# A hybrid attention block on eight cores: the products on zeros at its start are taken out

## The chip, the cores and the metric

The kernel runs on all eight NeuronCores of one Trainium2 chip, in two dies of four (cores 0 to 3 and 4 to 7). Every core runs the same program on its own rows, with no traffic between the cores. The metric is the device time of the slowest core, in microseconds.

## The reference

One layer of a decoder trunk, in float32, for 1024 tokens of width 1024. The part that matters here comes first:

```
h    = rmsnorm(x, g_mix)
proj = einsum('bsd,de->bse', h, w_in)     # q, k, v of 3 dilation groups, sliding-window q, k, v, two gates
A    = dilated attention, mixed per head by softmax of the log-sum-exp
B    = sliding-window attention with sinks
x   += (sigmoid(gA) * (A @ W_a) + sigmoid(gB) * (B @ W_b)) @ W_out
x   += cross attention to 256 memory tokens
x   += relu(rmsnorm(x) @ W1)^2 @ W2
out  = rmsnorm(x)
```

None of it has a product on zeros: those in the kernel write to a bank that nothing reads.

## The kernel before

Each core owns 128 tokens (every fourth of one half of the sequence). It also computes keys and values of five tiles of 128 near tokens and of one tile of past ones. All weights, 85 chunks of 128 x 2048 float32, stream through every core in one fixed order, into a ring of raw buffers. ScalarE rounds a chunk to its high part `w_hi`, and VectorE subtracts to get the low part `w_lo`. The activations are split in the same way. A product is then three matmuls: high by high, high activation by low weight, low activation by high weight.

The order of all work on each engine is written out by hand, and semaphores tie the engines together.

**The start.** SP issues the loads: the first block of features (`x_feat[0]`, 128 x 640), then the first quarter of weight chunk 0 (512 columns, semaphore `first_in`), `x_feat[1]`, the other three quarters of chunk 0, more features, chunk 1 and so on (lines 319 to 332). ScalarE writes `act_hi` for a block of features (line 412) and the high parts of chunk 0 in three pieces (`first_hi_part`, line 379: first quarter, second quarter, the second half). VectorE writes the low parts (lines 741 and 805).

**TensorE, lines 1226 to 1258.** It waits for the zeros, which GpSimd writes behind the ones (lines 364 and 365), and runs six products of 128 x 128 by 128 x 448 zeros into bank 7. It waits for the first quarter of raw weights (`first_in`) and runs one more, of 288 columns. Then come six steps over the first two weight chunks. In step k it goes over five tiles of near tokens three times, 15 matmuls of 512 columns: `act_hi` by `w_hi` (line 1247), `act_hi` by `w_lo` (line 1250), `act_lo` by `w_hi` (line 1253). Step 0 needs the first quarter of chunk 0, step 1 the second quarter, steps 2 and 3 the second half, steps 4 and 5 the first half of chunk 1. Behind step 0 stands the pause, two products of 192 columns of zeros (`PAUSE`, line 1256). Each float32 product on zeros shows as two instructions in the trace, and a product of the split parts as one.

Behind the six steps come the last two steps tile by tile, and among them the sums of the squares of each token (`token_sums`, line 1262), which are matmuls against a column of ones. From there on TensorE works through the rest of the weight chunks in order, up to the last chunk of the second MLP weight (line 1650). A short tail of VectorE and ScalarE work normalises the result, and two transfers write it out.

The zeros lie in the region of SBUF that later holds a tile of the memory tokens.

Of the kernel before, what the change touches and what calls it, by code (L numbers as in the profile page):

```python
# [21 lines left out]
F32 = mybir.dt.float32  # L22
# [6 lines left out]
P = 128  # L29
# [4 lines left out]
D = 1024  # L34
# [16 lines left out]
NEAR = 5  # L51
# [14 lines left out]
VX = (41, 46, 47, 48)  # L66
W_CO, MLP = 49, 53
N_CHUNK = 85
WARM, WARM_COLS = 6, 448
FILL, FILL_COLS = 1, 288  # L70

PAUSE, PAUSE_COLS = (2,), 192
FIRST_TURNS = 6
SUMS_FIRST = 4
CW = 2048
# [72 lines left out]
def hybrid_block(nc, x_turned, x_own, mem, pos, weights, g_mix, g_mem, g_cross, g_mlp, g_final, gate_bias, sink_rows,  # L148
                 dil_mask, swa_mask, freq, identity, out):
    ctx = ExitStack()  # L150
    with ctx:
        def sb(name, *shape, dt=F32, stack=ctx):
            return stack.enter_context(nc.sbuf_tensor(name, [P, *shape], dt))

        def sem(name):
            return ctx.enter_context(nc.semaphore(name))

        def overlay(name, words, *layouts):

            made = []  # L160
            for layout in layouts:
                with ExitStack() as st:
                    made.append([sb(n, *shape, dt=dt, stack=st) for n, dt, *shape in layout])
            sb(name, words)
            return made
# [31 lines left out]
        k2T, k3T, v2, v3, qT, qsT, gates, at_hi, at_lo, bt_hi, bt_lo = strided  # L197
        raw = raw + raw_extra
        _, hT_hi, hT_lo = hidden_t
        own_hi, own_lo = sb("own_hi", KD, P, dt=F32R), sb("own_lo", KD, P, dt=F32R)  # L200
        (past_hi, past_lo), (mem_hi,), raw_past = overlay(
# [4 lines left out]
            [("rope_a", F32, NCOL), ("rope_b", F32, NCOL), ("rot0", F32, NCOL), ("rot1", F32, NCOL)],  # L206
            [("mem_lo", F32R, KD, MEM)], [("raw11", F32, CW)])
        rot = [rot0, rot1]
        (zeros,), (mem_tile,), (ks_rot,), (x_res,) = overlay(
            "region_x", D, [("zeros", F32, P + WARM_COLS)], [("mem_tile", F32, D)], [("ks_rot", F32, NEAR, P)],  # L210
            [("x_res", F32, D)])
        (k1T, v1), (kx, vx), x_feat_near, raw_near = overlay(
            "region_near", 2 * NEAR * NCOL, [("k1T", F32, 4, NEAR_TOKENS), ("v1", F32, NEAR, NCOL)],
# [2 lines left out]
        (ksT, vs), (qxT,) = overlay(  # L216
            "region_swa", 2 * NEAR_TOKENS, [("ksT", F32, NEAR_TOKENS), ("vs", F32, NEAR, P)], [("qxT", F32, KD, P)])
        (sp, pT), (xp, xpT), (hid,), x_feat, (ang, turns_), (_, raw9) = overlay(
            "region_soft", 4 * 3 * WIN, [("sp", F32, 2, 3 * WIN), ("pT", F32, 2, 3 * WIN)],
            [("xp", F32, XH, MEM), ("xpT", F32, 2 * XH, P)],  # L220
# [5 lines left out]
        bank = [ctx.enter_context(nc.psum_tensor(f"bank{b}", [P, NCOL], F32)) for b in range(8)]  # L226
# [4 lines left out]
        first_in, first_hi, first_lo = sem("first_in"), sem("first_hi"), sem("first_lo")  # L231
# [11 lines left out]
        ones_ready, xf_sq, sq_added, sum_done = sem("ones_ready"), sem("xf_sq"), sem("sq_added"), sem("sum_done")  # L243
# [118 lines left out]
        @block.gpsimd  # L362
        def _(pool):
            pool.memset(ones[:, :], 1.0).then_inc(ones_ready, 1)
            pool.memset(zeros[:, :], 0.0).then_inc(ones_ready, 1)
            pool.wait_ge(mix_in, 16)
            pool.wait_ge(past_in, 16)
            pool.tensor_tensor(past_gain[:, :, :], past_raw[:, :, :], g_col[:, :].unsqueeze(2).broadcast_to([P, KD, P]), ALU.mult)\
                .then_inc(past_mul, 1)
# [781 lines left out]
        def _(pe):  # L1151
# [26 lines left out]
            def rows(c, k, width=NCOL):  # L1178
                cols = slice(k * width, (k + 1) * width)
                return w_hi_t[c % W_RING][:, cols], w_lo_t[c % W_RING][:, cols]  # L1180
# [36 lines left out]
            def near(t):  # L1217
                return act_hi[:, :, t * P:t * P + P], act_lo[:, :, t * P:t * P + P]
# [4 lines left out]
                transposes(name, [src[:, k * P:k * P + P] for k in range(4 * b, 4 * b + 4)])  # L1223


            pe.wait_ge(ones_ready, 2)
            for n in range(WARM):
                pe.matmul(bank[7][:, 0:WARM_COLS], zeros[:, 0:P], zeros[:, P:P + WARM_COLS], start=True, stop=True)  # L1228

            def fill(count, cols):  # L1230
                for n in range(count):
                    pe.matmul(bank[7][:, 0:cols], zeros[:, 0:P], zeros[:, P:P + cols], start=True, stop=True)

            pe.wait_ge(first_in, 16)
            fill(FILL, FILL_COLS)


            def near_step(k, t):
                hi, lo = near(t)
                return product(bank[t][:, :], hi[:, k, :], lo[:, k, :], *rows(V1 + k // 4, k % 4), k == 0, k == KD - 1)  # L1240

            for k in range(FIRST_TURNS):
                whi, wlo = rows(V1 + k // 4, k % 4)
                pe.wait_ge(xf_hi, k + 1)
                pe.wait_ge(*((w_hi, 1), (first_hi, 1), (w_hi, 2), (w_hi, 2), (w_hi, 3), (w_hi, 3))[k])
                for t in range(NEAR):
                    pe.matmul(bank[t][:, :], near(t)[0][:, k, :], whi, start=k == 0, stop=False)
                pe.wait_ge(*((w_lo_v, 1), (first_lo, 1), (w_lo_v, 2), (w_lo_v, 2), (w_lo_v, 3), (w_lo_v, 3))[k])
                for t in range(NEAR):
                    pe.matmul(bank[t][:, :], near(t)[0][:, k, :], wlo, start=False, stop=False)  # L1250
                pe.wait_ge(xf_lo, k + 1)
                for t in range(NEAR):
                    ins = pe.matmul(bank[t][:, :], near(t)[1][:, k, :], whi, start=False, stop=False)
                if k == 3:
                    ins.then_inc(w_used, 1)
                if k < len(PAUSE):

                    fill(PAUSE[k], PAUSE_COLS)

            pe.wait_ge(xf_lo, KD)  # L1260
            chunk_ready(V1 + 1)
            def token_sums(first, end, added):

                pe.wait_ge(sq_added, added)
                for i in range(first, end):
                    cols = slice(i * P, i * P + P) if i < OWN else slice(P, NEAR_TOKENS, RES)
                    ins = pe.matmul(bank[7][:, i:i + 1], x_sq[:, cols], ones[:, :], start=True, stop=True)
                return ins

            for t in range(NEAR):  # L1270
                for k in range(FIRST_TURNS, KD):
                    ins = near_step(k, t)
                    if t == 2 and k == FIRST_TURNS:
                        token_sums(SUMS_FIRST, TILES, KD + 2).then_inc(sum_done, 1)
                ins.then_inc(acc_done if t < NEAR - 1 else w_used, 1)
                if t == 1:
                    token_sums(0, SUMS_FIRST, KD - 1)
# [296 lines left out]
            for h in range(XH):  # L1574
                if h % 2 == 0:
                    pe.wait_ge(tr_act, TURN[f"qx{h // 2}"] + 1)
                for kk in range(2):
                    ins = pe.matmul(bank[h // 2][:, h % 2 * MEM:h % 2 * MEM + MEM], qxT[:, 2 * h + kk, :], kx[:, 2 * h + kk, :],
                                    start=kk == 0, stop=kk == 1)
# [187 lines left out]
```

## Time and profile before

| | us |
|---|---|
| median of 3 runs | 407.63 (407.51 to 407.95) |
| the profiled execution, its own time | 407.25 |
| span of its slowest core, first to last instruction | 405.4 |
| spans of all cores | 404.7 to 405.4 |

All times in the rows are from the first instruction of the core that is shown. A timeline row merges neighbours of one line: start, duration of the whole group, engine (PE is TensorE's matmuls, PEld its weight loads), line, operation, tiles, how many, and in brackets the idle time ahead of it with what ended it. The end of a matmul is modelled, so starts are what to compare. A duration can be longer than the distance to the next start.

### The profile page before, as it was taken

How to read it: one execution, taken by the hardware profiler on the slowest of the kernel's cores; microseconds unless marked ns; L12 is line 12 of the kernel's file. 1: busy time of each engine (PE TensorE's matmuls, PEld its weight loads, DVE VectorE, ACT ScalarE, POOL GpSimd, SP SyncE). 2: the span in 40 equal slices, each digit the busy share in tenths (PEclk: the TensorE clock that was granted, in tenths of full speed). 3: DMA queues.
4: the chain of work that ended last, by engine and by line, in shares of the span. 5: the costliest groups of instructions: out<-in, count | busy, mean ns of one | idle time of the engine just before them, and what ended most of it. 6: DMA issues, size and time to landing. Idle time of an engine off the chain costs nothing.

```text
span 405.4 us, 5856 instructions; the slowest of 8 cores (404.7 to 405.4 us)
## 1 busy us (share of the span) xinstructions
PE 397.2 (98%) x2293; PEld 333.0 (82%) x2293; DVE 312.4 (77%) x445; ACT 271.3 (67%) x366; POOL 2.7 (1%) x7
## 2 busy tenths in 40 slices
PE   8999999999999999999999999999999999999994
PEld 4888888988877778777799898989988888888883
DVE  1798867569987848799864799874469988998885
ACT  3783714266655495877793757885568988888772
POOL 0010000000000000000000000000000000000000
PEclk9999999999999999999999999999999999999998
DMA  8999240059995925856679998989499999999901
GB/s 198 332 329 338 69 156 0 2 162 311 301 266 206 308 107 178 234 210 209 210 231 310 334 341 294 322 253 337 137 296 321 342 336 346 337 339 349 324 3 52
DMA packets 17051, 98.64 MB, mean 243 GB/s; under 512 B 2304, under 2 KB 3584, under 8 KB 6144
## 3 DMA queue, kind: packets, MB, share of 16 engines
q1 hardware_dynamic: 16592, 97.55, 73.3%
q10 hardware_dynamic: 432, 0.73, 0.6%
q8 instruction: 18, 0.29, 0.3%
q14 instruction: 9, 0.07, 0.1%
HBM read 97.74 MB, written 0.52 MB: 242 GB/s over the span
## 4 chain that ended last, share of the span: by engine, by line
PE 89%; DVE 7%; ACT 2%; issue 1%; POOL 0%; DVEq 0%; POOLq 0%
PE bank L1201 14%; PE bank L1208 13%; PE bank L1203 12%; PE bank L1169 5%; PE bank L1184 5%; PE bank L1185 5%; PE bank L1188 5%; PE bank L1641 4%; PE bank L1650 4%; PE bank L1646 4%; DVE w_lo L749 3%; PE bank L1495 2%; PE bank L1496 2%; PE bank L1497 2%; PE bank L1214 2%; PE bank L1228 2%
## 5 line engine op out<-in xcount | busy, mean ns | idle before, releaser
L749 DVE TENSOR_TENSOR w_lo<-raw,w_hi 128x1024 fp32r<-128x1024 f32 x168 | 196.6, 1221 | 37.7 <-ACT w_hi L389 36.5
L389 ACT ACTIVATE w_hi<-raw 128x1024 fp32r<-128x1024 f32 x168 | 167.6, 1052 | 30.8 <-PE bank L1208 8.8
L1201 PE MATMUL bank<-w_hi,own_hi 128*128 128x512 f32 x208 | 79.7, 401 | 0.0
L1203 PE MATMUL bank<-w_hi,own_lo 128*128 128x512 f32 x176 | 68.8, 391 | 0.0
L1208 PE MATMUL bank<-w_lo,own_hi 128*128 128x512 f32 x208 | 55.8, 390 | 0.0
L1208 PEld LDWEIGHTS bank<-w_lo,own_hi 128*128 128x128 f32 x208 | 39.1, 188 | 8.3
L1201 PEld LDWEIGHTS bank<-w_hi,own_hi 128*128 128x128 f32 x208 | 38.9, 188 | 8.5 <-issue 1.2
L1203 PEld LDWEIGHTS bank<-w_hi,own_lo 128*128 128x128 f32 x176 | 33.1, 188 | 6.3
L1184 PE MATMUL bank<-w_hi,mem_hi 128*128 128x256 f32 x64 | 18.5, 289 | 0.0
L1495 PE MATMUL bank<-mem_hi,w_hi 128*128 128x256 f32 x64 | 18.4, 287 | 0.0
L877 DVE TENSOR_TENSOR rope_a<-bank,cos_t 128x512 f32<-128x512 f32 (+1 forms) x18 | 10.4, 578 | 10.3 <-PE bank L1188 7.0
L1185 PE MATMUL bank<-w_lo,mem_hi 128*128 128x256 f32 x64 | 18.1, 283 | 0.0
L1497 PE MATMUL bank<-mem_hi,w_lo 128*128 128x256 f32 x64 | 18.1, 283 | 0.0
L1188 PE MATMUL bank<-w_hi,mem_lo 128*128 128x256 f32 x64 | 18.1, 283 | 0.0
L1496 PE MATMUL bank<-mem_lo,w_hi 128*128 128x256 f32 x64 | 18.1, 283 | 0.0
L1641 PE MATMUL bank<-w_hi,hT_hi 128*128 128x512 f32 (+1 forms) x68 | 17.4, 378 | 0.0
L1646 PE MATMUL bank<-w_hi,hT_lo 128*128 128x512 f32 (+1 forms) x68 | 17.3, 377 | 0.0
L1650 PE MATMUL bank<-w_lo,hT_hi 128*128 128x512 f32 (+1 forms) x68 | 17.3, 377 | 0.0
L399 ACT ACTIVATE pT<-bank 128x512 f32<-128x512 f32 (+1 forms) x20 | 9.4, 514 | 10.7 <-PE bank L1169 10.7
L1201 PE MATMUL bank<-w_hi,act_hi 128*128 128x512 f32 x40 | 15.8, 394 | 0.0
L1184 PE MATMUL bank<-w_hi,act_hi 128*128 128x256 f32 (+1 forms) x50 | 15.7, 313 | 0.0
L1203 PE MATMUL bank<-w_hi,act_lo 128*128 128x512 f32 x40 | 15.6, 390 | 0.0
(210 smaller groups left out, 685.5 us busy)
## 6 DMA issues: line engine op xcount, KB each, us to landing
raw<-in_weights SPq DMA_DIRECT2D x84, 1024.0 KB, 10.7
x_feat<-in_x_turned SPq DMA_DIRECT2D x8, 320.0 KB, 10.5
gates<-in_gate_bias SPq DMA_DIRECT2D x1, 1024.0 KB, 9.8
raw<-in_weights SPq DMA_DIRECT2D x1, 768.0 KB, 9.5
past_raw<-in_x_turned SPq DMA_DIRECT2D x1, 512.0 KB, 13.6
gain<-in_g_mem SPq DMA_DIRECT2D x1, 512.0 KB, 11.5
gain<-in_g_cross SPq DMA_DIRECT2D x1, 512.0 KB, 13.8
mem_tile<-in_mem SPq DMA_DIRECT2D x1, 512.0 KB, 15.1
```

The costliest lines, as they stand in the source:

```text
L389: act.activation(w_hi_t[c % W_RING][:, cols], raw[RAW_SLOT[c]][:, cols], ACT.Copy).then_inc(w_hi, 1)
L749: dve.tensor_tensor(w_lo_t[c % W_RING][:, cols], raw[RAW_SLOT[c]][:, cols], w_hi_t[c % W_RING][:, cols].bitcast(F32), ALU.subtract).then_i ...
L1184: pe.matmul(dst, hi, whi, start=first, stop=False)
L1185: pe.matmul(dst, hi, wlo, start=False, stop=False)
L1188: return pe.matmul(dst, lo, whi, start=False, stop=last)
L1201: pe.matmul(dst, hi[:, 4 * part + k, :], whi, start=part == 0 and k == 0, stop=False)
L1203: pe.matmul(dst, lo[:, 4 * part + k, :], whi, start=False, stop=False)
L1208: ins = pe.matmul(dst, hi[:, 4 * part + k, :], rows(c, k)[1], start=False, stop=low_ready is None and part == 1 and k == 3)
L1495: pe.matmul(dst, whi[:, cols], mem_hi[:, k, :], start=k == 0, stop=False)
L1641: pe.matmul(dst, hT_hi[:, i % 2, k, :], rows(c, k)[0][:, cols], start=k == 0 and (i == 0 or last and half == 1), stop=False)
L1646: pe.matmul(dst, hT_lo[:, i % 2, k, :], rows(c, k)[0][:, cols], start=False, stop=False)
L1650: ins = pe.matmul(dst, hT_hi[:, i % 2, k, :], rows(c, k)[1][:, cols], start=False, stop=k == 3 and (last or i == FB - 2 and half == 1))
```

## The change

GpSimd no longer writes the zeros, and their tile is gone. TensorE runs none of the six products in front, neither the product behind the arrival nor its wait for `first_in`, and not the pause behind step 0. Its first instruction that waits is now the first of step 0, for `act_hi` of block 0 and the high part of the first quarter. The wait for the ones moves to the token sums. ScalarE's own wait for the ones stays as it was.

```diff
-WARM, WARM_COLS = 6, 448
-FILL, FILL_COLS = 1, 288
-
-PAUSE, PAUSE_COLS = (2,), 192
...
-        (zeros,), (mem_tile,), (ks_rot,), (x_res,) = overlay(
-            "region_x", D, [("zeros", F32, P + WARM_COLS)], [("mem_tile", F32, D)], [("ks_rot", F32, NEAR, P)],
+        (mem_tile,), (ks_rot,), (x_res,) = overlay(
+            "region_x", D, [("mem_tile", F32, D)], [("ks_rot", F32, NEAR, P)],
             [("x_res", F32, D)])
...
             pool.memset(ones[:, :], 1.0).then_inc(ones_ready, 1)
-            pool.memset(zeros[:, :], 0.0).then_inc(ones_ready, 1)
...
-            pe.wait_ge(ones_ready, 2)
-            for n in range(WARM):
-                pe.matmul(bank[7][:, 0:WARM_COLS], zeros[:, 0:P], zeros[:, P:P + WARM_COLS], start=True, stop=True)
-
-            def fill(count, cols):
-                for n in range(count):
-                    pe.matmul(bank[7][:, 0:cols], zeros[:, 0:P], zeros[:, P:P + cols], start=True, stop=True)
-
-            pe.wait_ge(first_in, 16)
-            fill(FILL, FILL_COLS)
...
                 if k == 3:
                     ins.then_inc(w_used, 1)
-                if k < len(PAUSE):
-
-                    fill(PAUSE[k], PAUSE_COLS)
...
             def token_sums(first, end, added):
 
+                pe.wait_ge(ones_ready, 1)
                 pe.wait_ge(sq_added, added)
```

## Rows read from the trace of the kernel before

**Rows 1.** Page of the slowest core: span, and part 1, busy us (share) xinstructions

```profile
span 405.4 us, 5856 instructions; the slowest of 8 cores (404.7 to 405.4 us)
...
PE 397.2 (98%) x2293; PEld 333.0 (82%) x2293; DVE 312.4 (77%) x445; ACT 271.3 (67%) x366; POOL 2.7 (1%) x7
```

**Rows 2.** Waits, slowest core: waited for, us in total, times, longest us

```profile
POOL past_gain L368 <- DMA past_raw<-in_x_turned: 20.9, 1, 20.9
...
PE bank L1228 <- POOL zeros L365: 1.4, 1, 1.4
...
PE bank L1169 <- ACT k2T L399: 0.6, 1, 0.6
```

**Rows 3.** Timeline, core 2, zero products: start us, us, engine line op, xcount

```profile
1.40 7.18 PE L1228 MATMUL bank<-zeros 128*128 128x448 f32 x12 [1.40 <-POOL zeros L365]
...
2.31 0.34 PEld L1228 LDWEIGHTS bank<-zeros 128*128 128x128 f32 x1 [0.41 <-issue]
...
3.06 0.34 PEld L1228 LDWEIGHTS bank<-zeros 128*128 128x128 f32 x1 [0.41 <-issue]
...
6.54 0.19 PEld L1228 LDWEIGHTS bank<-zeros 128*128 128x128 f32 x1 [0.19 <-issue]
6.92 0.19 PEld L1228 LDWEIGHTS bank<-zeros 128*128 128x128 f32 x1 [0.19 <-issue]
```

**Rows 4.** Timeline, zero products of cores 0, 1 and 7, in this order

```profile
1.40 7.35 PE L1228 MATMUL bank<-zeros 128*128 128x448 f32 x12 [1.40 <-POOL zeros L365]
1.40 6.49 PE L1228 MATMUL bank<-zeros 128*128 128x448 f32 x12 [1.40 <-POOL zeros L365]
1.40 6.87 PE L1228 MATMUL bank<-zeros 128*128 128x448 f32 x12 [1.40 <-POOL zeros L365]
```

**Rows 5.** Timeline, core 2: ScalarE's splits and TensorE's first step

```profile
8.52 0.63 ACT L379 ACTIVATE w_hi<-raw 128x512 fp32r<-128x512 f32 x1 [2.78 <-DMA raw<-in_weights]
...
9.29 1.38 PE L1247 MATMUL bank<-w_hi,act_hi 128*128 128x512 f32 x5
...
11.64 1.58 ACT L379 ACTIVATE w_hi<-raw 128x512 fp32r<-128x512 f32 x2 [1.12 <-DMA raw<-in_weights]
11.64 1.29 PE L1253 MATMUL bank<-w_hi,act_lo 128*128 128x512 f32 x5
...
12.78 0.81 PE L1232 MATMUL bank<-zeros 128*128 128x192 f32 x4
...
13.29 1.46 PE L1247 MATMUL bank<-w_hi,act_hi 128*128 128x512 f32 x5
...
16.08 2.01 ACT L389 ACTIVATE w_hi<-raw 128x1024 fp32r<-128x1024 f32 x2 [1.43 <-DMA raw<-in_weights]
```

**Rows 6.** Timeline, core 4: the same

```profile
6.14 0.63 ACT L379 ACTIVATE w_hi<-raw 128x512 fp32r<-128x512 f32 x1 [1.61 <-DMA raw<-in_weights]
...
8.24 1.53 PE L1247 MATMUL bank<-w_hi,act_hi 128*128 128x512 f32 x5
...
11.22 1.58 ACT L379 ACTIVATE w_hi<-raw 128x512 fp32r<-128x512 f32 x2 [2.82 <-DMA raw<-in_weights]
...
12.41 1.46 PE L1247 MATMUL bank<-w_hi,act_hi 128*128 128x512 f32 x5
```

**Rows 7.** Timeline, cores 2 and 4: the last four products

```profile
398.72 0.64 PE L1650 MATMUL bank<-w_lo,hT_hi 128*128 128x256 f32 x4
397.88 0.64 PE L1650 MATMUL bank<-w_lo,hT_hi 128*128 128x256 f32 x4
```

**Rows 8.** Timeline, cores 7 and 0: split of the first quarter

```profile
8.02 0.63 ACT L379 ACTIVATE w_hi<-raw 128x512 fp32r<-128x512 f32 x1 [3.32 <-DMA raw<-in_weights]
6.53 0.63 ACT L379 ACTIVATE w_hi<-raw 128x512 fp32r<-128x512 f32 x1 [1.93 <-DMA raw<-in_weights]
```

**Rows 9.** Cores: span, mean granted clock

```profile
core 4: 404.9 us, clock 0.996
```

**Rows 10.** Windows, core 2: stretch, busy us (x) of PE PEld DVE ACT POOL, clock, DMA, GB/s

```profile
402.00:405.40 3.40, 0.00 (x0) 0.00 (x0) 0.28 (x1) 0.34 (x1) 0.00 (x0) 0.53 0.41 154
```

## The prediction

> **What bounds the kernel now.** I read the page's span and busy shares first. TensorE is busy for 98% of the span [rows 1], so what matters is whether the rest of that span is a wait. The waits of TensorE say it is not: behind its first instruction it has one wait of 0.6 us in 405.4 us [rows 2]. Every product has its operands before TensorE is free, except at the very start. So the end of the kernel is the start of the first real product, plus the time that TensorE takes for its stream.
>
> The second thing to see is how rigid that stream is. Compare core 2 and core 4. The second step of the real products starts at 13.29 us on core 2 [rows 5] and at 12.41 us on core 4 [rows 6], 0.88 us apart. Their last group of four products starts at 398.72 and at 397.88 us [rows 7], 0.84 us apart. Over 385 us nothing gives back or adds more than 0.04 us. I take it that any shift of the second step is passed on in full, both ways.
>
> The third is the start itself, the timeline of core 2. The zero products begin at 1.40 us, and their weight loads first stand 0.75 us apart (2.31, 3.06), later 0.38 us (6.54, 6.92), for one and the same tile of 448 columns [rows 3]. The clock column reads 1.00 there, but a halving of the spacing of equal instructions is the step from 1.2 to 2.4 GHz, and I go by the spacing. So the array starts at its lower level, and the zero products are what it runs while the weights are still on their way. The real products from 9.29 us on are at the upper level at once: five take 1.14 us (11.64 to 12.78), 0.227 us each [rows 5].
>
> The fourth is who is late. The first quarter of the weights is split into its high part from 8.52 us on core 2 [rows 5] and from 8.02 us on core 7, but from 6.53 us on core 0 [rows 8] and from 6.14 us on core 4 [rows 6]. Cores 1, 2, 5 and 7 are late, cores 0, 3, 4 and 6 early. The time of the program is that of its slowest core, so a late one sets it; core 4's span is 404.9 us against 405.4 us [rows 1, 9].
>
> **The change, part by part.** *The six products in front* (12 instructions in the trace) end at 8.58 us on core 2, 1.40 + 7.18 [rows 3], and the high part of the first quarter is there at 8.52 + 0.63 = 9.15 us [rows 5]. On a late core they hold nothing up, so taking them away starts nothing earlier. On an early core they do: core 4's high part is ready at 6.14 + 0.63 = 6.77 us, yet its first product starts at 8.24 us [rows 6], so 1.4 us of early start come free there.
>
> What is lost is the clock. Without zero products the array is at its lower level when the first real product starts, and it rises only behind some stretch of products. I price that stretch from what it cost the zero products. On core 2 these took 7.18 us [rows 3]. At the upper level 12 instructions at 0.375 us would be 4.50 us, plus 0.16 us for the first one (1.40 to 2.31 is 0.91 us, 0.16 over the slow spacing of 0.75) and some 0.16 us by which any group's duration stands over its spacing (L1253: 1.29 us long, the next group 1.14 us later [rows 5]). The excess is 7.18 - 4.50 - 0.32 = 2.36 us. The same sum gives 2.53 us on core 0 (7.35), 1.67 on core 1 (6.49) and 2.05 on core 7 (6.87) [rows 4]; the other four lie between. The slow stretch is twice the excess, 3.3 to 5.1 us. Time spent at half speed costs half of it whatever the tile is, so the real products should pay the same: 1.67 to 2.53 us. The stretch is a new draw on every core and the slowest of four late cores counts, so I choose above the middle, 2.15 us. The first step is 15 products, 3.4 us at the upper level; a slow stretch of 4.3 us lies within it.
>
> By the Trainium skill (TensorE: Matmul & The Clock Gate, Back-to-back issue gap) a product of 512 columns stands 427 ns from the next at 1.2 GHz, which is 1.88 times this trace's 227 ns and not twice; an excess worked out so would be 0.47 of the slow stretch, 2.0 us in place of 2.15.
>
> *The product behind the arrival* runs from about 8.54 us to 9.29 us on core 2, and the high part is ready at 9.15 us [rows 5]. Removing it gains between 0 and 0.14 us; the first load of the real product stands right behind the high part, so I take 0.
>
> *The pause* is two products, four instructions, from 12.78 to 13.29 us [rows 5]: 0.51 us straight on the path, since the second quarter's high part, which the second step waits for, is ready at 11.64 + 0.63 = 12.27 us (ScalarE's two L379 are the second quarter, at 0.63 like the first, and the rest). Removing it gives 0.51 us back, on the early cores too, down to the point where that high part becomes the bound (11.22 + 0.63 = 11.85 us on core 4 [rows 6]). The next part of the weights, for the fifth step, is being split from 16.08 us on [rows 5], two steps ahead of its use.
>
> *On the other queues.* GpSimd's memset of the zeros goes; behind it GpSimd waits 20.9 us for a transfer [rows 2], so it is worth nothing. TensorE's wait for the ones now stands in front of the token sums, behind all eight steps of the first tiles, while the memset of the ones is GpSimd's first work: nothing. ScalarE waits for the same first count as before. No DMA is added, removed or moved. A later first step lets VectorE and ScalarE run further ahead, which is worth nothing while TensorE waits for neither.
>
> **The sum.** On core 2: +2.15 - 0.51 = +1.64 us. On core 4: the high part at 6.77, 0.14 to the first product as on core 2, 3.49 us of products (9.29 to 12.78) and 2.15 us of excess give 12.55 us, against 12.41 before, so early cores hardly move and stay ahead. The profiled execution took 407.25 us with a span of 405.4; the median of three is 407.63, 0.38 above it. I put the shift on the median: 407.63 + 1.6 = **409.2 us**. With the excess between 1.67 (and the 0.14 gained) and 2.53 the shift is +1.0 to +2.0 us, 408.6 to 409.6; with the spread of the runs, 408.4 to 409.9.
>
> **The rivals.** *A, the forecast*: the slow stretch moves onto the first step. 0.80.
>
> *B, the ramp hides under the second quarter* (not slower). On a core whose first quarter comes at 6.1 to 6.5 us the ramp fills a wait. The second step then starts at 11.9 to 12.9 us, and the pause is gone. If the late cores became early, all would look like core 4: about 404.9 + 1.8 = 406.7 to 407.2 us, no slower. The point of decision is the first quarter's arrival, 1.64 us before core 2's: a split that starts by 8.52 - 1.64 = 6.9 us. Four of eight cores show it, but all must, and nothing in the change touches a transfer. 0.05.
>
> *C, a longer ramp*: the real products wait for their rise longer than the zero ones did, with the whole first step slow: +3.4 - 0.51 = +2.9 us, 410.5 us, and more if it reaches into the second. For it: no row here shows the array rising on products of real data. Against it: they stand as close together as the zero ones, and no core needed over 5.1 us. 0.08.
>
> *D, the zero products do not set the clock* (the change doesn't do what it costs): the rise comes by itself some 5 to 6.5 us into the program. Then only the pause counts: 407.63 - 0.51 = 407.1 us. Against it: after the last product the granted clock falls again, 0.53 from 402 us on [rows 10], so the level follows what TensorE does. By the Trainium skill (TensorE: Matmul & The Clock Gate, What's actually happening) the throttled state is the default and activity releases it, by which D is excluded. 0.07.
>
> **How the numbers follow.** 0.2% is 0.8 us, about what a measurement of this kernel can tell from no change. A lies above 408.4, so it is slower nearly throughout; C is slower; B and D fall within 0.2% but for a small part of B. That gives slower 0.86, same 0.12, faster 0.02. The range takes in A's bounds and reaches to C: 408.3 to 410.5 us. B and D are left out, and so is what of C lies past 410.5.
>
> **What would show it.** In the changed trace: the first real product at about 9.3 us on the late cores and 6.9 us on the early ones; its neighbours 0.43 to 0.45 us apart for some ten products, then 0.227; the second step at 14.3 to 15.3 us on late cores and still near 12.4 on early ones; no wait of TensorE between the steps; and the last four products on the slowest core at about 400.4 us. Late cores that show 0.227 us from the first product on would prove D. A second step past 15.9 us would prove C. A first product far from 9.3 us on every core would prove that the arrivals moved, which I hold fixed. The forecast is wrong, too, if the shift of the second step and that of the last products differ by more than 0.1 us.

## The result, and the profile after

The changed kernel takes 409.76 us (median of 4 runs, 409.04 to 410.44) against 407.57 us before: slower by 2.2 us, ratio 1.0051 with a 95% interval of 1.0039 to 1.0063. The forecast was 409.2 us, with a range of 408.3 to 410.5. The profiled execution is the shortest of the four, 409.04 us with a span of 407.2. In some executions of several kernels here, the one before among them, cores were granted only 0.81 of the clock in pairs for a good part of the run; ratios leave these out except in two results that have no others, and there I read the cores at full clock.

The start of the slowest core of the changed kernel, core 0, as a timeline. Lines are shifted by the edit: L374 is the split of the first weights, and L1230, L1233 and L1236 are the three groups of a step.

```profile
8.19 0.63 ACT L374 ACTIVATE w_hi<-raw 128x512 fp32r<-128x512 f32 x1 [2.98 <-DMA raw<-in_weights]
...
8.97 2.47 PE L1230 MATMUL bank<-w_hi,act_hi 128*128 128x512 f32 x5 [8.97 <-ACT w_hi L374]
...
11.24 2.34 PE L1233 MATMUL bank<-w_lo,act_hi 128*128 128x512 f32 x5
...
13.37 1.88 PE L1236 MATMUL bank<-w_hi,act_lo 128*128 128x512 f32 x5
...
15.09 1.32 PE L1230 MATMUL bank<-w_hi,act_hi 128*128 128x512 f32 x5
...
16.25 1.30 PE L1233 MATMUL bank<-w_lo,act_hi 128*128 128x512 f32 x5
```

These answer to [rows 5]. The first two products start 0.56 us apart (8.97 and 9.53), and from there on each stands 0.427 us behind the one before, up to 14.22 us. Over whole groups this is 2.27 us for the first five (8.97 to 11.24), 2.13 us for the next (to 13.37), and 1.72 us for the last, because the level rises among them. From 14.63 us on they stand 0.23 us apart. The first step takes 6.12 us where it took 3.49 on core 2 before, an excess of 2.63 us. The first product starts 0.15 us behind the end of the split (8.19 + 0.63 = 8.82), as it did with the product on zeros in between.

The waits of TensorE in the changed kernel, and the last four products of core 0, which answer to [rows 2] and [rows 7]:

```profile
PE bank L1230 <- ACT w_hi L374: 9.0, 1, 9.0
PE bank L1164 <- ACT k2T L394: 0.6, 1, 0.6
```

```profile
400.37 0.64 PE L1631 MATMUL bank<-w_lo,hT_hi 128*128 128x256 f32 x4
```

The waits of core 0 are as before: one at the start, one of 0.6 us. Against core 2 of before the last products come 1.65 us later. The sum closes: excess 2.63, the pause 0.51 less, the first product 0.32 us earlier in this execution (8.97 against 9.29), which gives 1.80 us at the second step (15.09 against 13.29), and 0.15 us that comes back behind it. The span grew by 1.8 us, a little more, since core 0 takes 6.8 us from its last products to its end where core 2 took 6.7.

That 0.15 us is the second half of what the pause costs. Before, the first group behind the pause took 1.30 us up to the next group (13.29 to 14.59); here it takes 1.16 us (15.09 to 16.25).

An early core, core 4, answers to [rows 6]:

```profile
6.32 0.63 ACT L374 ACTIVATE w_hi<-raw 128x512 fp32r<-128x512 f32 x1 [1.11 <-DMA raw<-in_weights]
...
7.09 2.47 PE L1230 MATMUL bank<-w_hi,act_hi 128*128 128x512 f32 x5 [7.09 <-ACT w_hi L374]
...
12.42 1.39 PE L1230 MATMUL bank<-w_hi,act_hi 128*128 128x512 f32 x5
```

It starts 1.15 us earlier than before (7.09 against 8.24), spends it on the slow stretch and begins its second step at 12.42 us, where it began at 12.41. The slow stretch alone doesn't set this start: the high part of the second quarter was ready at 11.64 + 0.63 = 12.27 us, and the second step begins 0.39 us behind the last product of the first (12.03 us) and not 0.23. The prediction had named this bound for early cores. Its span is 404.5 us, where it was 404.9.

```profile
core 0: 407.2 us, clock 0.996
core 1: 405.0 us, clock 0.995
core 2: 407.1 us, clock 0.996
core 3: 405.7 us, clock 0.995
core 4: 404.5 us, clock 0.998
```

The spans of all cores lie between 404.5 and 407.2 us; before they lay between 404.7 and 405.4. Every core makes a draw of the slow stretch. In front of the weights it was hidden, and it is visible now.

### The profile page after: what moved, and what is told of

It is laid out like the page before. It is cut to its first block, busy times and chain, and to the rows that moved or that the text cites. A ratio compares the mean times of both kernels' runs of the same rounds, so it can differ in the third digit from the quotient of the medians.

```text
span 407.2 us, 5821 instructions; the slowest of 8 cores (404.5 to 407.2 us)
## 1 busy us (share of the span) xinstructions
PE 391.3 (96%) x2275; PEld 330.7 (81%) x2275; DVE 312.2 (77%) x445; ACT 271.7 (67%) x366; POOL 2.9 (1%) x6
## 4 chain that ended last, share of the span: by engine, by line
PE 87%; DVE 7%; ACT 2%; DMA 2%; issue 1%; SPq 0%; DVEq 0%
PE bank L1196 14%; PE bank L1203 13%; PE bank L1198 12%; PE bank L1164 5%; PE bank L1179 5%; PE bank L1183 5%; PE bank L1180 5%; PE bank L1631 4%; PE bank L1622 4%; PE bank L1627 4%; DVE w_lo L744 3%; PE bank L1230 2%; PE bank L1476 2%; PE bank L1233 2%; PE bank L1478 2%; PE bank L1477 2%
## 5 line engine op out<-in xcount | busy, mean ns | idle before, releaser
L1230 PE MATMUL bank<-w_hi,act_hi 128*128 128x512 f32 x30 | 9.0, 435 | 9.0 <-ACT w_hi L374 9.0
L1196 PE MATMUL bank<-w_hi,act_hi 128*128 128x512 f32 x40 | 15.8, 394 | 0.0
```

The costliest lines, as they stand in the source:

```text
L1196: pe.matmul(dst, hi[:, 4 * part + k, :], whi, start=part == 0 and k == 0, stop=False)
```

## The experiments

Each kernel is the one before with the edit shown, unless it says otherwise. `before` is the kernel before on the same chip.

**The pause alone.** A pause left out, doubled and halved. All three keep the zero products in front.

```diff
-PAUSE, PAUSE_COLS = (2,), 192
+PAUSE, PAUSE_COLS = (), 192      # e1, e7
+PAUSE, PAUSE_COLS = (4,), 192    # e5
+PAUSE, PAUSE_COLS = (1,), 192    # e9
```

> Only the pause behind the first step is gone, the zero products in front and behind the arrival stay. Theory (the slow stretch is paid by zero products, the pause is plain time on the path): 0.5 us faster than the kernel before, some 407.1 us, second step 0.5 us earlier on every core, first product already at the upper clock level. Rival (the pause holds the clock up or hides a wait): no gain or slower, with a new wait of TensorE in front of the second step.

Measured: 426.99 us against 407.51, ratio 1.0493 (1.0473 to 1.0512). This sets executions with cores at 0.81 of the clock against executions without. The rival named a wait in front of the second step, and the slowest core has none. In the profiled execution the loss is a clock level on four of eight cores. Busy time, granted clock and DMA in two stretches of core 0 (span 424.6 us), then the same of core 2 (405.0 us):

```profile
10.00:14.00 4.00, 4.00 (x20) 3.28 (x19) 2.88 (x4) 2.95 (x5) 0.00 (x0) 1.00 1.05 363
18.00:22.00 4.00, 4.00 (x17) 3.34 (x16) 3.59 (x6) 4.00 (x7) 0.00 (x0) 0.81 1.05 341
```

```profile
10.00:14.00 4.00, 4.00 (x19) 3.33 (x18) 2.80 (x4) 2.97 (x5) 0.00 (x0) 1.00 1.03 372
18.00:22.00 4.00, 4.00 (x20) 3.30 (x19) 3.59 (x5) 4.00 (x7) 0.00 (x0) 1.00 1.07 364
```

The third figure from the end is the clock: on core 0 it goes from 1.00 to 0.81, on core 2 it stays at 1.00. The four cores at full clock have spans of 404.3 to 405.0 us, where the kernel before has 405.2 on average on that chip. The median tests neither side's sum, but all six executions had such cores, so the rival's other half, that the pause holds the clock up, is not refuted on this chip. The same kernel on another chip:

> The kernel without the pause again, since on four of eight cores of its first run the granted clock read 0.81 from 16 us on, which nothing in the profile of before foretold. If that belongs to the missing pause, cores come in pairs at 0.81 again and the time is near 427 us; if it belonged to that chip or hour, all cores stay at 1.00 and the time is 0.5 us under the kernel before, 407.1 us.

Measured: 406.81 us against 407.47, ratio 0.9985 (0.9976 to 0.9994), full clock in all of its 11 executions. The second of the two cases, on this chip: plain time. Its core 0, with the product behind the arrival, then the first and second step, then the last four products:

```profile
8.71 0.75 PE L1232 MATMUL bank<-zeros 128*128 128x288 f32 x2 [0.51 <-DMA raw<-in_weights]
9.47 1.40 PE L1247 MATMUL bank<-w_hi,act_hi 128*128 128x512 f32 x5
...
12.99 1.30 PE L1247 MATMUL bank<-w_hi,act_hi 128*128 128x512 f32 x5
14.13 1.29 PE L1250 MATMUL bank<-w_lo,act_hi 128*128 128x512 f32 x5
```

```profile
398.27 0.64 PE L1650 MATMUL bank<-w_lo,hT_hi 128*128 128x256 f32 x4
```

Each step follows at once, and from the second step to the last products it is 398.27 - 12.99 = 385.28 us, where it was 398.72 - 13.29 = 385.43 with the pause. This is the 0.15 us again.

> The pause is doubled, four products of 192 columns on zeros where there were two; all else is the kernel before. Theory (TensorE's stream is rigid from the second step to the end): one more pause, so its 0.65 us by four instructions of 0.16 us, some 408.2 us, and the same shift at the second step and at the last products. Rival (slack further on takes it up): under 0.2 us slower.

Measured: 408.1 us against 407.51, ratio 1.0015 (1.0001 to 1.0029), 0.59 us where 0.65 was expected. On core 2 the pause now takes 1.17 us (12.96 to 14.13) where it took 0.51, and the last products start at 399.53, 385.40 us behind the second step, so no slack takes it up:

```profile
12.96 1.46 PE L1232 MATMUL bank<-zeros 128*128 128x192 f32 x8
14.13 1.44 PE L1247 MATMUL bank<-w_hi,act_hi 128*128 128x512 f32 x5
```

> One product of zeros in the pause in place of two. Theory (the pause is plain time): 0.32 us by two instructions of 0.16 us come back, less the 0.14 us that the step pays once for the switch, so 0.2 to 0.3 us faster, some 407.3 us. Rival (the length of the pause decides whether the clock is granted in full): cores in pairs at a lower granted clock in more executions than in the kernel before.

Measured: 407.16 us against 407.47, ratio 0.9992 (0.9983 to 1.0002). The interval takes in 1, but the value, 0.31 us, is at the upper end of what was expected. The rival counted executions with cores at 0.81, and they were more here: 3 of 11, against 2 of 29 of the kernel before. With so few the difference is not clear of chance, and the rival stays open. The four lengths stand in one row: 406.81, 407.16, 407.47 and, on the other chip, 408.1 against 407.51. The stream behind the second step takes up none of it. At full clock the pause is 0.66 us of plain time, of which I had priced 0.51.

**The product behind the arrival.**

```diff
-            pe.wait_ge(first_in, 16)
-            fill(FILL, FILL_COLS)
```

> Only the product behind the arrival is gone; six in front and the pause stay. Theory (the first real product stands behind the high part, and the level holds over a gap of 0.7 us): 0 to 0.14 us faster, no difference that can be measured. Rival (this product keeps the level up through the gap): first real products 0.43 us apart on late cores, over 1 us slower.

Measured: 407.4 us against 407.47, ratio 0.9999 (0.9989 to 1.0009). It is worth nothing that can be measured, either way. In its slowest core TensorE sits idle for 1.24 us behind the last zero product and still runs its first real products at the upper level, 0.24 us apart:

```profile
1.40 6.65 PE L1228 MATMUL bank<-zeros 128*128 128x448 f32 x12 [1.40 <-POOL zeros L365]
9.30 1.37 PE L1245 MATMUL bank<-w_hi,act_hi 128*128 128x512 f32 x5 [1.24 <-ACT w_hi L379]
10.51 1.30 PE L1248 MATMUL bank<-w_lo,act_hi 128*128 128x512 f32 x5
```

> The pause and the product behind the arrival are gone, the six zero products in front stay. Theory: the same as without the pause alone, between 0 and 0.14 us faster than that, some 407.0 to 407.1 us; TensorE idles up to about 0.7 us between the last zero product and the first real one and keeps the upper level. Rival (the gap lets the clock fall): first real products 0.43 to 0.45 us apart, 1.5 us or more slower.

The edit is this one and that of e1 together. Measured: median 427.01 us on the chip of the first run without the pause, for the same reason. Its one execution at full clock on all cores, the profiled one, took 407.06 us against 407.51; one execution is little, but its slowest core is core 7, whose weights came late, and the seven others have spans of 403.6 to 404.7 us. It fits the theory and doesn't prove it.

**The six products in front.**

```diff
-WARM, WARM_COLS = 6, 448
+WARM, WARM_COLS = 0, 448
```

> Only the six zero products in front are gone; the one behind the arrival and the pause stay. Theory: the slow stretch begins with the fill at the raw quarter's arrival, which at the lower level takes some 0.96 us and ends 0.3 us behind the high part; the rest of the stretch falls on the first step. So between the changed kernel and the one with the pause alone: 409.8 to 410.2 us. Rival (one product behind the arrival is enough to bring the level up): 407.6 us.

Measured: 409.99 us against 407.69, ratio 1.0055 (1.0041 to 1.0069). The time lies in the expected range and the rival falls: the one product left does not raise the level. The order is not the expected one, though: it was to lie between the changed kernel and the one with the pause alone, and it lies above both (409.76 us, and 409.18 below; 409.57 us). On core 5, the slowest, the split ends at 8.79 + 0.63 = 9.42 us and the first real product starts at 9.59, so the product behind the arrival hardly holds it up in its start. But the first group takes 2.54 us up to the next one (9.59 to 12.13), where it took 2.27 in the changed kernel, and the step is as slow as there.

```profile
8.79 0.63 ACT L379 ACTIVATE w_hi<-raw 128x512 fp32r<-128x512 f32 x1 [3.52 <-DMA raw<-in_weights]
8.90 1.30 PE L1232 MATMUL bank<-zeros 128*128 128x288 f32 x2 [8.90 <-DMA raw<-in_weights]
9.59 2.75 PE L1247 MATMUL bank<-w_hi,act_hi 128*128 128x512 f32 x5
12.13 2.33 PE L1250 MATMUL bank<-w_lo,act_hi 128*128 128x512 f32 x5
```

Next, no product in front and none behind the arrival, only the pause (the edits of e3 and e8 together).

> The six zero products in front and the one behind the arrival are gone, the pause stays. Theory: the slow stretch falls on the first real step and the pause adds its 0.51 us on top, so 0.5 us slower than the changed kernel: some 410.2 us, 2.6 us slower than the kernel before. Rival (the pause only costs where TensorE would otherwise be ahead of the weights): equal to the changed kernel, 409.7 us.

Measured: 409.57 us against 407.51, ratio 1.0054 (1.0041 to 1.0067). The rival's number is the nearer one, and the expected 410.2 us was not reached. In the trace the pause is there and costs what it always does (core 6, the slowest):

```profile
13.35 1.90 PE L1251 MATMUL bank<-w_hi,act_lo 128*128 128x512 f32 x5
15.08 0.81 PE L1232 MATMUL bank<-zeros 128*128 128x192 f32 x4
15.60 1.45 PE L1245 MATMUL bank<-w_hi,act_hi 128*128 128x512 f32 x5
```

So I suspected the draws of the slow stretch. Both kernels on one chip:

> The changed kernel beside the one with the pause alone, on the same chip: 1.5 to 2.2 us slower than the kernel before (its two results so far), some 409.0 to 409.7 us.

> The pause alone (no zero products in front, none behind the arrival), beside the changed kernel. Theory (the pause is 0.5 us of plain time here too, and the first run's 409.57 us hid it in the draws of the slow stretch): 0.4 to 0.7 us slower than the changed kernel in the median. Rival (on a first step at the lower level the pause costs nothing): within 0.2 us of it.

Measured: the changed kernel had cores at 0.81 in every execution, median 429.37 us (ratio 1.0536, 1.0521 to 1.0552, so not at equal clock); the one with the pause had 429.45 us, with three executions at full clock of 409.42 to 409.61 us (ratio 1.005, 1.0035 to 1.0064). The medians say nothing of the pause. What can be compared are the cores at full clock: their spans average 406.01 us in the changed kernel (20 of 48) and 406.53 us with the pause (46 of 64). That is 0.52 us per core, with an interval of some 0.5 us to either side. It agrees with the pause as plain time, but the expectation and its rival spoke of the slowest core, which makes the time, and for that one it stays open. The changed kernel's own expectation, 409.0 to 409.7 us, was tested by no execution here.

**The size of the slow stretch.** The changed kernel once more, unedited.

> The changed kernel again, for the size of the term that was priced at 2.15 us. Theory (the stretch at the lower level is a new draw on every core in every execution, as its 3.3 to 5.1 us on zeros were): times between 408.6 and 410.4 us, a median within 0.4 us of 409.7, and in the new profile another order of the cores, with stretches between some 3.5 and 6 us. Rival (the stretch is a property of the core): the same cores have the same stretches within 0.3 us.

Measured: 409.18 us against 407.69, ratio 1.0035 (1.0023 to 1.0047), 0.5 us under the 409.7 us that I had named, which is outside the 0.4 us that I had allowed, with single times from 408.75 to 409.61 us. Core 0, the slowest again, and then core 2:

```profile
9.00 2.48 PE L1230 MATMUL bank<-w_hi,act_hi 128*128 128x512 f32 x5 [9.00 <-ACT w_hi L374]
...
15.36 1.30 PE L1230 MATMUL bank<-w_hi,act_hi 128*128 128x512 f32 x5
```

```profile
9.13 2.47 PE L1230 MATMUL bank<-w_hi,act_hi 128*128 128x512 f32 x5 [9.13 <-ACT w_hi L374]
...
14.61 1.29 PE L1230 MATMUL bank<-w_hi,act_hi 128*128 128x512 f32 x5
```

Core 2's first step takes 5.48 us, where it took 6.25 us (8.88 to 15.13) in the first profile, and core 0's 6.36 where it took 6.12. So it is a draw, and the rival falls for core 2. Two profiles are few, but the spans agree: over the four executions of the first result core 2 had 407.1, 406.0, 404.5 and 406.8 us, which takes in the arrival of its weights.

The zero products make the same draw. In the profile of the kernel without the pause they last 7.76 us on core 2:

```profile
1.40 7.76 PE L1228 MATMUL bank<-zeros 128*128 128x448 f32 x12 [1.40 <-POOL zeros L365]
```

The prediction's sum gives 7.76 - 4.50 - 0.32 = 2.94 us for it, more than the 2.53 us of its longest and more than the 2.87 us that core 0 paid here.

**Three products in front, none behind the arrival, no pause.**

> Three zero products in front in place of six, no product behind the arrival and no pause. They run from 1.4 to some 5.9 us, then TensorE idles until the weights are there (1 us on early cores, 3.3 us on late ones). Theory: most cores reach the upper level within the three or shortly behind, and the level holds over a gap of a few us, as it did 3 to 5 us behind the last product of the kernel before: first real products at the upper level on most cores, 407.1 us if on all late ones, up to 409 where one late core still climbs. Rival (only work right up to the first real product counts): every core starts slow, 409.7 us as the changed kernel.

Measured: 409.42 us against 407.69, ratio 1.0041 (1.0028 to 1.0054). The theory allowed 407.1 to 409 us, so the time is outside it and nearer to the rival's 409.7. Neither ground held whole. Core 2, its slowest in the profile, by stretches:

```profile
4.30:7.70 3.40, 1.04 (x3) 0.19 (x1) 0.89 (x1) 0.83 (x1) 0.00 (x0) 1.00 0.83 114
7.80:14.50 6.70, 5.00 (x12) 4.01 (x13) 3.22 (x4) 4.02 (x6) 0.00 (x0) 0.50 1.02 380
14.60:20.00 5.40, 5.40 (x25) 4.42 (x25) 3.81 (x5) 3.49 (x5) 0.00 (x0) 1.00 0.98 299
```

Three products did bring the level up, and then TensorE sat idle for 4.16 us until 9.50 us. The granted clock fell to 0.50 within that idle time, from about 7.7 us, and the first step was as slow as without any zero products (5.86 us, 9.50 to 15.36). Core 3 had a gap of 0.91 us and ran at the upper level, which the rival excluded. Between the two lies core 0, with a gap of 1.85 us:

```profile
7.73 1.58 PE L1245 MATMUL bank<-w_hi,act_hi 128*128 128x512 f32 x5 [1.85 <-ACT w_hi L379]
9.11 2.33 PE L1248 MATMUL bank<-w_lo,act_hi 128*128 128x512 f32 x5
11.24 1.77 PE L1251 MATMUL bank<-w_hi,act_lo 128*128 128x512 f32 x5
```

Its first group still takes 1.38 us, but the next one takes 2.13: the level fell although TensorE was at work again. Core 7 did the same behind a gap of 2.58 us, and on core 6, behind 2.07 us, the level fell among the first five. So what counts is not only that the level was reached, but that the work in front goes on until the weights are nearly there. I had taken the 3 to 5 us at the end of the kernel for how long the level holds; here it fell on core 2 some 2.4 us behind the last zero product (1.40 + 3.94 = 5.34).

## Why the prediction was right, and where it was off

**What bounds the kernel** held: TensorE's stream is rigid. Four lengths of the pause came out at the end as they went in, and on the late cores, which make the time, no new wait of TensorE shows behind the first step. Early cores do wait for the second quarter, as the prediction said they could: core 4 of the changed kernel some 0.16 us (0.39 - 0.23), core 1 of its second profile 0.71 us, core 3 with three products in front 1.03 us.

**The mechanism** held: the slow stretch moved from the zero products to the real ones, on all eight cores (the first group takes 2.47 to 2.48 us on each). Rival D (the level rises by itself) falls on every core: in the changed kernel core 0 still runs at the lower level at 13 us, where the kernel before was at the upper one by 7 us. Rival C (a stretch longer than on zeros, with the whole first step slow) falls in the profiled executions: a step slow throughout would last 0.56 + 14 x 0.427 = 6.54 us, and the slowest one is 6.36 us. That came near, and C was priced too high: by these spacings it costs 6.54 - 3.49 = 3.05 us and not 3.4, so its time would be 410.2 us. The longest of the four runs took 410.44 us and has no trace; whether a core was slow for a whole step there, or late, is open. Rival B (the ramp hides under the second quarter) is what core 4 did, 12.42 us against 12.41; but in every profile some cores were late. The forecast of 12.55 us for its second step had the excess as the only bound, and the second quarter set it in fact.

**The excess was mis-sized.** I took 2.15 us with an upper end of 2.53. The slowest core paid 2.63 us in one profile and 2.87 us in the other (6.36 - 3.49). The step that failed is the choice of the value: the eight cores of one execution are eight draws, and the largest of them is no upper end for a program that takes the slowest core of each execution. The excess was short by 0.5 to 0.7 us, and that the median still lies within the 408.4 to 409.9 us of the sum, at its upper end, owes something to luck: the error in the pause, below, ran the other way. What the change makes scatter are the spans of the cores, 404.5 to 407.2 us where they were 404.7 to 405.4. For the time itself this isn't shown: it lies between 408.75 and 410.44 us in ten executions, but the kernel before ranged from 407.46 to 408.70 us in ten on one chip.

**Half speed did not cost half.** The slow products stand 0.427 us apart and the fast ones 0.227, so a slow stretch costs 0.47 of its length. On core 0 it lasted from 8.97 to some 14.6 us, 5.6 us, and cost 2.63. The step "costs half of it whatever the tile is" fails here; the first group's mean of 0.454 us comes from its first gap of 0.56 alone. On the 4.3 us that I had taken this is worth 0.15 us and would have made the excess smaller. What made it large is a stretch of 5.6 us. The spacing of 427 ns in the Trainium skill (TensorE: Matmul & The Clock Gate, Back-to-back issue gap) agrees with the 0.427 us of this trace.

**The pause was mis-sized** as well: 0.66 us in place of 0.51, since the group behind it loses another 0.15 us. This worked against the first error. With 2.63 to 2.87 for the excess and 0.66 for the pause the sum is 2.0 to 2.2 us at an equal start, 409.6 to 409.8 us, beside the two measured shifts of 2.2 and 1.5 us.

**The test that I set** came out against the forecast by a little: I wrote that the forecast would be wrong if the shifts of the second step and of the last products differ by more than 0.1 us. They differ by 0.15 us, and its cause is the pause, not slack: from the second step to the last products it is 385.28 us in the changed kernel and 385.28 without the pause alone, but 385.43 and 385.40 us with a pause.

**The part that the change adds up from**, measured one by one: the six products and the one behind the arrival are worth 2.1 us when they go (409.57 against 407.51), the latter alone nothing, and the pause gives 0.66 back. 2.1 - 0.66 is 1.4 us, near the second shift and below the first. Each of these is the slowest of eight draws on its own chip, so they can't be added to better than some tenths of a us.

## What to carry to other kernels

Idle time of TensorE ahead of its first operands is the place to pay for the clock's rise: six worthless products there buy 2 us behind them, and they have to run on until shortly before the weights come (a gap of 1.24 us cost nothing, gaps of 1.85 us and more let the level fall). A price that differs from core to core and from run to run is to be taken from the slowest of many draws, not from a value near the middle of eight. Filler inside the stream is another matter: the pause stood on the path of a kernel whose TensorE waits for nothing, and cost its full length plus the restart of the group behind it. Without it the kernel took 406.81 us, less than both kernels of this study, on the one chip where all its executions had the full clock. On another all six took over 426 us, so this record doesn't say that leaving it out is safe.

## What the runs showed of the hardware

- A level of the granted clock at 0.81, on cores in pairs (0 and 1, 4 and 5 in the profile above), from 16 us on. The kernel without the pause had it in all 6 executions on one chip, where the kernel before had it in 4 of 11, and in none of 11 on another. On the first of these chips all kernels without the pause had it in 13 of 14 executions, and those with a pause in 5 of 21, so there the two go together; on the second they don't (none of 11 without the pause, 2 of 29 for the kernel before, 3 of 11 with half a pause, 3 of 12 without the product behind the arrival). The changed kernel had it in all 6 executions on a third chip, where the kernel before had it in none of 11, and in none of ten elsewhere. What brings it on is open.
- Of two neighbouring cores (0 and 1, 2 and 3, 4 and 5, 6 and 7) one gets the first quarter of the weights late. Before, core 4 could split from 6.14 us on and core 5 from 8.26. In the changed kernel's profile cores 0 and 1 start their products at 8.97 and 7.32 us. Which of the two is late changes from profile to profile: core 0 was the early one before.
- A gap of 1.24 us between twelve zero instructions and the real products left the level up, and so did 0.91 us behind six. Behind six, after gaps of 1.85 to 2.58 us, the first real products ran at the upper level and later ones of the same step at the lower; a gap of 4.16 us lost the level before them.
